# A causal depthwise convolution laid out as four time phases x 32 channels

### What does this kernel compute?

```python
def _conv_mixer(h, ctx, w_pw1, b_pw1, w_dw, b_dw, ln_g, ln_b, w_pw2, b_pw2):
    a = h @ w_pw1 + b_pw1                                        # (B, L, 2D)
    glu = a[..., :D_MODEL] * jax.nn.sigmoid(a[..., D_MODEL:])    # (B, L, D)
    full = jnp.concatenate([ctx.astype(glu.dtype), glu], axis=1) # (B, 30+L, D)
    conv = lax.conv_general_dilated(                             # 31 taps, one filter per channel
        full, w_dw[:, None, :].astype(full.dtype), window_strides=(1,), padding='VALID',
        dimension_numbers=('NWC', 'WIO', 'NWC'), feature_group_count=D_MODEL) + b_dw
    y = jax.nn.silu(_layernorm(conv, ln_g, ln_b))
    return y @ w_pw2 + b_pw2, full[:, -30:]
...
    # each layer: x += mixer(RMSNorm(x)); x += SwiGLU(RMSNorm(x)); one final RMSNorm
```

### Which lines change?

A chunk of 128 channels becomes four groups of 32; the partitions hold 4 time phases x 32 channels of one group, so that 31 taps become 9 shifts of a block weight matrix W9 (128 x 128, one diagonal 32 x 32 block for each pair of phases). The columns of a product are the 256 time steps of a phase in one half (1024 tokens) of the prompt. Tokens come in permuted within each 128, and the host undoes it at the end. Gated values are moved into the phase layout by 16 transfers for two chunks (shuffle_in), and back after the Silu by 32 (ln_job), all on SyncE's queue. The sample tokens' convolution goes to GpSimd (products) and VectorE (sums). The prompt goes through the mixer in two halves; within a half, pairs of chunks alternate between projection and convolution. LayerNorm of the first half runs during the second half; that of the second half runs during gate and up of the first feed-forward slice, 256 wide, for tiles 0 and 1. Weight blocks of this layer are 256 columns wide instead of 512. Later stages change in addresses and names, and the spatial weights are permuted.

```diff
-                    mms = [(cv[:, :n], DG[:, dslot, k, :], G[:, c, k:k + n]) for k in range(KW)]
...
-                mms = [(cv[:, :64], DG[:, dslot, k, :], GLUS[:, c, :, k:k + 4]) for k in range(KW)]
...
-                    op(POOL, lambda dslot=dslot, wsrc=wsrc, isrc=isrc: nc.gpsimd.tensor_tensor(
-                        out=DG[:, dslot, :, :], in0=isrc, in1=wsrc, op=ALU.mult), (IDBr, VECr), (DGr[dslot],))
...
+    def dma_batch(q, pairs, reads=(), writes=()):
+        _deps(q, reads, writes)
+        ent = bsems[dstate["b"] % len(bsems)]
...
+        for out, in_ in pairs:
+            q.e.dma_start(out=out, in_=in_).then_inc(ent[0], 16)
+            ent[1] += 16
...
+        def w9_fill(limit=10 ** 9):
...
+            while w9["built"] - w9["used"] < NW9 and w9["built"] < 2 * NG and k < limit:
...
+                out = W9[sl][:].rearrange("p s (q i) -> p (s q) i", q=NPH)
+                i0 = IDS[:].unsqueeze(1).broadcast_to([128, NSH * NPH, 32])
+                i1 = WV[:, g, :].unsqueeze(2).broadcast_to([128, NSH * NPH, 32])
+                op(POOL, lambda out=out, i0=i0, i1=i1: nc.gpsimd.tensor_tensor(out=out, in0=i0, in1=i1, op=ALU.mult),
+                   (IDSr, WVr), (W9r[sl],))
...
+        def shuffle_in(gb):
+            pairs = [(GA[gb][32 * q:32 * q + 32, :, b, 8:8 + HC], GST[gb][32 * b:32 * b + 32, :, q, :])
+                     for b in range(4) for q in range(NPH)]
+            dma_batch(SP, pairs, (GSTr[gb],), (GAr[gb],))
...
+        def conv_chunk(c, cc, gb):
+            for hb in range(2):
...
+                    for s in range(NSH):
+                        fns.append(lambda cv=cv, e=e, b=b, sl=sl, s=s: nc.tensor.matmul(
+                            cv[:, e * HC:(e + 1) * HC], W9[sl][:, s, :], GA[gb][:, cc, b, 8 - s:8 - s + HC],
+                            start=(s == 0), stop=(s == NSH - 1)))
...
+        def ln_job(h, c):
+            cs = CONV[:, 4 * c:4 * c + 4, :]
+            op(DVE, lambda: nc.vector.tensor_tensor(out=cs, in0=cs, in1=MEAN[:].unsqueeze(1).broadcast_to([128, 4, HC]),
+                                                    op=ALU.subtract), (MEANr,), (CONVr[c],))
...
+            for b in range(4):
+                g = 4 * c + b
+                op(ACT, lambda b=b, g=g: nc.scalar.activation(out=Y[:, c % 2, b, :], in_=CONV[:, g, :], func=AF.Silu,
+                                                              bias=vcol(V_PLNB, g), scale=vcol(V_PLNG, g)),
+                   (CONVr[c], VECr), (Yr,))
+            if c % 2 == 1:
...
+                pairs = [(hv[32 * b:32 * b + 32, k, :, q, :],
+                          Y[32 * q:32 * q + 32, k % 2, b, :].rearrange("p (t u) -> p t u", t=2))
+                         for k in (c - 1, c) for b in range(4) for q in range(NPH)]
+                dma_batch(SP, pairs, (Yr,), [HTr[k][t] for k in (c - 1, c) for t in (2 * h, 2 * h + 1)])
...
+        pair_pw1(1, 1, bjob)
+        pair_load(3)
+        pair_conv(1, 0, 1)
+        pair_pw1(1, 2, bjob)
...
+        pair_conv(1, 1, 1)
...
+        pair_conv(1, 3)
+        conv_fin()
+        norm_s2(1, V_FNG0)
...
+        jobs += [lambda c=c: ln_job(1, c) for c in range(8)]
+        run(2)
+        for t in (0, 1):
+            for j in range(2):
+                gu0(j, t)
+                run(2)
...
+        for t in (0, 1):
+            for m in range(8):
+                dn0(m, t)
+        for t in (2, 3):
+            for m in range(8):
+                pw2_unit(Pw[m // 2], RP[m // 2].res, m, t)
```

More of the change, by code:

```diff
@@ L319, in issue_block @@
             _commit(("D", ent[0], ent[1]), (), (r,))
[L321 to L335, removed]
+            if d[0] == "col" and d[2] is None:
+                dma(SP, sc_ap, dst, (r,), (wsc_res[key],))
@@ new lines, in load @@
+            return dst
+        O_RA, O_GST, O_GA, O_W9, O_SIG, O_CONV = 0, 16384, 24576, 33024, 46848, 50944
+        O_CC, O_MR, O_Y, O_G32B, O_G32, O_TAIL, O_HCV, O_CB4, O_MR4 = (
+            83712, 87808, 89856, 93952, 96000, 97024, 97536, 99584, 101632)
+        RA = [Slot(f"RA{i}", O_RA + 4096 * i, 2048, None) for i in range(4)]
+        GST = [at(f"GST{i}", [128, 2, NPH, HC], BF16, O_GST + 4096 * i) for i in range(2)]
+        GSTr = [Res(), Res()]
+        GA = [at(f"GA{i}", [128, 2, 4, 8 + HC], BF16, O_GA + 4224 * i) for i in range(2)]
@@ new lines, in build @@
+        GAr = [Res(), Res()]
+        GAHr = [Res(), Res()]
+        NW9 = 6
+        W9 = [at(f"W9_{i}", [128, NSH, 128], BF16, O_W9 + 2304 * i) for i in range(NW9)]
+        W9r = [Res() for _ in range(NW9)]
+        SIG = [at(f"SIG{i}", [128, 512], F32, O_SIG + 2048 * i) for i in range(2)]
+        SIGr = [Res(), Res()]
+        CONV = at("CONV", [128, NG, HC], F32, O_CONV)
+        CONVr = [None] * 8
+        CC = at("CC", [128, 4, 2, HC], BF16, O_CC)
+        CBr, CSQr = Res(), Res()
+        MEAN = at("MEAN", [128, HC], F32, O_MR)
@@ L347, in build @@
-        op(POOL, lambda: nc.gpsimd.memset(ONESM[:], 1.0 / 1024.0), (), (ONESMr,))
[L348 to L352, removed]
+        blocks = [(xp, i * 128, 128, i // 4, (i % 4) * 128) for i in range(16)] + [(xs, 0, 64, 4, 0)]
@@ new lines, in xdma, with xtrans @@
+        def xdma(bi, buf, bufr):
+            src, r0, n, t, c0 = blocks[bi]
+            dma(SP, buf[:n, :], src[r0:r0 + n, :], (), (bufr,))
+        def xtrans(bi, buf, bufr):
+            src, r0, n, t, c0 = blocks[bi]
+            tok0 = TILES[t][0] + c0
+            for half in range(2):
+                pb, pbr = bank()
+                fns = []
+                for j in range(4):
+                    c = half * 4 + j
+                    fns.append(lambda pb=pb, j=j, c=c: nc.tensor.transpose(
+                        pb[:, j * 128:j * 128 + n], buf[:n, c * 128:(c + 1) * 128], IDENT[:n, :n]))
+                pe_multi(fns, (bufr, IDENTr), (pbr,))
+                src_ap = pb[:].rearrange("p (j n) -> p j n", j=4)[:, :, :n]
+                dst_ap = XT[:, half * 4:half * 4 + 4, tok0:tok0 + n]
+                wr = [XTr[half * 4 + j][t] for j in range(4)]
+                if half == 0:
+                    op(ACT, lambda d=dst_ap, s=src_ap: nc.scalar.copy(out=d, in_=s), (pbr,), wr)
+                else:
+                    op(DVE, lambda d=dst_ap, s=src_ap: nc.vector.tensor_copy(out=d, in_=s), (pbr,), wr)
@@ new lines, in build, with blkA, blkG, blkP @@
+        for bi in range(4):
+            xdma(bi, XIN[bi], XINr[bi])
+        dma(SP, VEC[:], vecs_d[:, :], (), (VECr,))
+        def blkA(j):
+            return ("col", w_pw1, None, 256 * j, 256)
+        def blkG(j):
+            return ("col", w_pw1, None, 1024 + 256 * j, 256)
+        def blkP(j):
+            return ("col", w_pw2, None, 256 * j, 256)
+        wsw = [nc.alloc_semaphore("s_wv"), 0]
+        nc_w = nc.gpsimd.dma_start(out=WV[:], in_=wv_d.rearrange("p (g s) -> p g s", g=NG))
@@ new lines, in build @@
+        wsw[1] += 16
+        nc_w.then_inc(wsw[0], 16)
+        _commit(("D", wsw[0], 16), (), (WVr,))
+        A0 = load(RA[0], blkA(0))
+        G0 = load(RA[1], blkG(0))
+        for bi in range(4, 8):
+            xdma(bi, XIN[bi], XINr[bi])
+        XIN2 = [at(f"XINB{i}", [128, D], F32, 0) for i in range(0)]
+        XS_IN = at("XSIN", [128, D], F32, O_GST)
+        XS_INr = Res()
+        xdma(16, XS_IN, XS_INr)
+        A1 = load(RA[2], blkA(1))
+        G1 = load(RA[3], blkG(1))
+        op(POOL, lambda: nc.gpsimd.memset(ONESM[:], 1.0 / 1024.0), (), (ONESMr,))
@@ new lines, in build, with run @@
+        jobs = []
+        def run(n=1):
+            for _ in range(n):
+                if jobs:
+                    jobs.pop(0)()
+        dma(SP, ncs[:, 0:26, :], sc.rearrange("(b r) d -> b r d", r=30)[:, 4:30, :], (), (), is_out=True)
+        w9_fill(2)
+        for bi in range(4):
+            xtrans(bi, XIN[bi], XINr[bi])
+        norm_s1(0)
+        for blk in range(4):
+            dma(SP, XIN[blk][:120, :], sc[blk * 120:(blk + 1) * 120, :], (), (XINr[blk],))
+        for bi in range(4, 6):
+            xtrans(bi, XIN[bi], XINr[bi])
@@ new lines, in build, with xb2_alloc @@
+        norm_s2(0, V_CNG)
+        for bi in range(6, 8):
+            xtrans(bi, XIN[bi], XINr[bi])
+        norm_s1(1)
+        xtrans(16, XS_IN, XS_INr)
+        GSTr[0] = Res(fence([XS_INr]))
+        GLUSr = Res(fence(XINr[5:8]))
+        op(POOL, lambda: nc.gpsimd.memset(GLUS[:, :, :, 30:34], 0.0), (), (GLUSr,))
+        PRr = Res(fence([ONESFr]))
+        xb2 = {}
+        def xb2_alloc():
+            if xb2:
+                return
+            hb = HTH[1][:].rearrange("p c n -> p (c n)").bitcast(F32)
+            for i in range(4):
+                xb2[i] = (hb[:, 1024 * i:1024 * i + 1024], Res())
@@ new lines, in build, with x2_job @@
+        xb2_alloc()
+        for i in range(4):
+            xdma(8 + i, *xb2[i])
+        def x2_job(i):
+            bi = 8 + i
+            xtrans(bi, *xb2[i % 4])
+            if i < 4:
+                xdma(bi + 4, *xb2[i % 4])
+            if i == 7:
```

(232 more changed lines are left out.)

982 lines of the change are left out of this document (409 added, 573 removed).

### What did one profiled run look like?

How to read it: one execution, slowest core, us unless ns; L and a number is a source line. 1 busy time by engine, 2 the same in 40 slices (tenths; PEclk the granted TensorE clock), 3 DMA queues, 4 the chain that set the end, 5 groups by cost and what they waited for, 6 DMA issues and landing times.

```text
span 1989.9 us, 27100 instructions; the slowest of 8 cores (1982.9 to 1989.9 us)
## 1 busy us (share of the span) xinstructions
PE 1724.2 (87%) x9298; PEld 820.0 (41%) x9298; DVE 910.6 (46%) x1330; ACT 455.1 (23%) x685; POOL 311.9 (16%) x111
## 2 busy tenths in 40 slices
PE   4598897886884999999999799779899999999974
PEld 3243333333441344444444344334434444444434
DVE  2323545435315635253442676676552533515284
ACT  2232434334223110101111122223111011010123
POOL 0365444353230000000000101100100000000021
PEclk8698999998996899999999899889899999999986
DMA  8924210210213222141322265222440421212013
GB/s 220 171 73 85 80 32 17 85 42 10 76 26 68 28 37 43 22 64 17 48 43 43 43 127 170 85 85 81 63 64 1 64 41 25 43 22 43 1 43 132
DMA packets 100081, 122.64 MB, mean 62 GB/s; under 512 B 2895, under 2 KB 89039, under 8 KB 99921
## 3 DMA queue, kind: packets, MB, share of 16 engines
q0 software_dynamic: 43264, 47.19, 16.4%
q1 hardware_dynamic: 56689, 73.73, 12.0%
HBM read 146.22 MB, written 23.58 MB: 85 GB/s over the span
## 4 chain that ended last, share of the span: by engine, by line
PE 76%; DVE 12%; ACT 5%; issue 4%; DMA 3%; POOL 0%; DVEq 0%; ACTq 0%; SPq 0%
PE ps L172 73%; DVE RSTD L248 3%; DMA xin<-xp 2%; DVE CONV L634 1%; DVE HT L430 1%; DVE CONV L632 1%; DVE XT L770 1%; DVE RS L624 1%; ACT L246 1%; PE ps L441 1%; PE ps L374 1%; DMA y_p<-OUTTb 1%; DVE VB L924 1%; ACT RSTD L246 1%; ACT L573 1%
## 5 line engine op out<-in xcount | busy, mean ns | idle before, releaser
L172 PE MATMUL ps<-HT,ring 128*128 128x512 bf16 (+1 forms) x5120 | 948.0, 348 | 80.8 <-ACT HT L636 21.9
L172 PEld LDWEIGHTS ps<-HT,ring 128*128 128x128 bf16 x5120 | 437.7, 99 | 584.8 <-issue 117.9
L172 PE MATMUL ps<-HID,ring 128*128 128x512 bf16 (+1 forms) x1760 | 334.3, 347 | 26.3 <-DVE RSTD L248 11.5
L760 DVE TENSOR_TENSOR HID<-ps,SG 128x512 bf16<-128x512 f32 (+1 forms) x220 | 127.5, 596 | 491.6 <-PE ps L172 491.0
L770 DVE TENSOR_TENSOR XT<-ps,XT 128x512 f32<-128x512 f32 (+1 forms) x480 | 269.7, 594 | 52.4 <-DVE XT L770 40.0
L758 ACT ACTIVATE SG<-ps 128x512 f32<-128x512 f32 (+1 forms) x220 | 115.1, 524 | 780.4 <-PE ps L172 776.6
L172 PE MATMUL ps<-GA,DG 128*128 128x512 bf16 x992 | 238.7, 401 | 44.7 <-DVE RS L624 12.8
L599 POOL TENSOR_TENSOR DG<-IDB,VEC 128x3968 bf16<-128x3968 bf16 x32 | 219.1, 6853 | 250.8 <-PE ps L172 250.8
L172 PEld LDWEIGHTS ps<-HID,ring 128*128 128x128 bf16 x1760 | 150.7, 99 | 208.3 <-issue 56.6
L172 PEld LDWEIGHTS ps<-GA,DG 128*128 128x128 bf16 x992 | 99.7, 102 | 178.0 <-issue 75.1
L248 DVE RECIPROCAL RSTD<-RSTD 128x512 f32<-128x512 f32 (+1 forms) x25 | 69.8, 2792 | 116.7 <-ACT RSTD L246 116.7
(11 more groups left out here) (115 smaller groups left out, 895.6 us busy)
## 6 DMA issues: line engine op xcount, KB each, us to landing
ring<-wsc_pw SPq DMA_DIRECT2D x18, 1024.0 KB, 7.6
ring<-wsc_in SPq DMA_DIRECT2D x12, 1024.0 KB, 5.7
ring<-w_gate POOLq DMA_DIRECT2D x10, 1024.0 KB, 10.3
ring<-w_up POOLq DMA_DIRECT2D x10, 1024.0 KB, 12.1
ring<-w_down POOLq DMA_DIRECT2D x10, 1024.0 KB, 16.7
xin<-xp SPq DMA_DIRECT2D x16, 512.0 KB
ring<-w_pw POOLq DMA_DIRECT2D x6, 1024.0 KB, 18.1
wsc_pw<-ring SPq DMA_DIRECT2D x6, 1024.0 KB
```

The costliest lines, as they stand in the source:

```text
L172: fns.append(lambda o=o, l=l, r=r, i=i: nc.tensor.matmul(o, l, r, start=(i == 0), stop=(i == n - 1)))
L760: op(DVE, lambda sg=sg, ub=ub, n=n, j=j, t0=t0: nc.vector.tensor_tensor(out=HID[:, j, t0:t0 + n], in0=ub[:, :n], in1=sg[:, :n], op=ALU.mul ...
```

### What were the times without the change?

| | before |
|---|---|
| median of 3 runs (lowest to highest) | 1993.02 us (1992.91 to 2114.05) |
| profiled execution | 1991.76 us |
| its span on the slowest core | 1989.9 us |
| TensorE busy | 1724.2 us (87%) |
| VectorE busy | 910.6 us (46%) |
| ScalarE busy | 455.1 us (23%) |
| GpSimd busy | 311.9 us (16%) |
| share of the chain that ended last, TensorE | 76% |

### What happened to the run time?

Slower: a run takes 1.8% more time than it did.

The changed kernel is slower: 2030.67 us (median of 10 runs) against 1993.11 us of the kernel before; the ratio is 1.0184, with a 95% interval of 1.0173 to 1.0196, so 1.8% longer. Some executions of a kernel take longer at a lower granted clock and are mostly left out of the ratios, but beside the two experiments that write the Silu in place three of the kernel before, at 2020 to 2022 us, were counted, so these two are also set against 1993.11 us. The profiled execution's slowest core has a span of 2027.7 us (1989.9 before).

A forecast was written before the change was run, and what follows sets the result against it. Up to about 640 us TensorE was taken to bound the convolution layer, mostly by the depthwise convolution. 1993 - 184 (TensorE) + 32 + 35 (exposed shuffles) - 22 - 20 (waits) = 1834 us; predicted 1830, range 1770 to 1895.

The forecast's parts named there:

- the output shuffles' price: Moving Silu results back from buffer Y: 32 us exposed in the first half, 35 us in the tail.
- The history's chain: Sample tokens' convolution: forecast only as 248 products, 11.3 us, leaving TensorE; no cost given for GpSimd or VectorE.
- waits that were to go: TensorE's waits: the old tail's 21.89 us, and perhaps 20 of 27.1 us of input wait.
- The first step that failed: SyncE's queue, output shuffles: 16 small transfers issue in 5.80 us, so a batch of 32 holds it about 11.6 us.
- The second step that failed: Tail after the last convolution: about 4 x 15 us against some 25 us of feed-forward work, 35 us exposed.
- The third: Sample tokens' convolution: 248 products, 11.3 us, leave TensorE; no other term for it in the sum.
- Blocks at 2.23 us each: GpSimd's weight blocks: 1152 elements instead of 3968, about 2.0 us each, claimed to keep up.
- TensorE's saving: Convolution layer: 173 us less from fewer, narrower products plus 11.3 us of sample tokens, about -184 us on the path.
- The start and the old tail: Convolution layer's ends: perhaps 20 of 27.1 us input wait goes, and the old tail's wait of 21.89 us.
- The rival that was named: All 139 us of issue and 16 landings of about 4 us open, first-half waits stay: about 2012 us; within 2% 0.05.
- the prediction's terms without any shuffle cost: Whole kernel: 1993 less 184 TensorE work, 22 old tail wait and 20 input wait, without the 32 and 35 exposed.

### Why was the prediction wrong?

The main cause of the loss: the convolution's results return to token order in 256 small transfers, which SyncE's queue issues at 0.64 us each, from one buffer that ScalarE fills again only after a whole batch has landed. With 16 straight transfers of the same bytes in their place, and nothing else changed, the kernel took 1929.92 us instead of 2030.67, which is less than the 1993.11 us before the change. The sample tokens' history on GpSimd and VectorE cost another 41 us: 1989.85 us without it, 1885.37 us without both.

The forecast of 1834 us was missed by 197 us, and the output shuffles' price is the smaller part of that. They had been given 67 us (32 in the first half, 35 in the tail) and cost at least 100.8: 34 us. The history's chain had no term: 41 us, or 45 with what the two gain only together (145.3 us). The rest, about 118 us, is there without either: with straight transfers and no history the kernel took 1885.37 us, where the other terms of the forecast give 1767. It lies in a smaller saving of TensorE and in waits that were to go or had been put at nothing; the last points below go through it.

- **The first step that failed: the price of the output shuffles.** That a batch holds the buffer, ScalarE and then TensorE was foreseen; its size was not. The prediction took 5.80 us for 16 small transfers, 0.36 us each, from stores of four rows to DRAM, and so 11.6 us for a batch of 32 and a tail of 4 x 15 us. The shuffle's transfers took 0.64 us each, a batch 20.5 us and a cycle 27.4 us (Silu 5.5, issue 20.5, landing 1.8). With two chunks in one transfer, twice the bytes and half the transfers, one issue still took 0.60 us, the cycle fell to 17.3 us and the kernel to 1968.9 us: in this range the price is per transfer.
- **The second step that failed: the cover.** Some 25 us of feed-forward work were to hide part of the tail, leaving 35 us open. But the Silu of that work stands behind the Silu into Y in ScalarE's queue, so TensorE idled for 95 us between 545 and 649 us. Straight transfers shortened the tail by 73.1 us. With each pair's results in a place of its own, ScalarE was free, yet TensorE still waited 54.09 us at the end for what stood in SyncE's queue (1982.19 us). For the first half 32 us were forecast and 27.8 came back with straight transfers; as a batch there took 20.5 us and not 11.6, that agreement is partly luck.
- **The shape of it in the profile.** SyncE's queue issued for 102.67 us from 543 us on, with gaps of some 7 us between the batches, while the DMA engines' busy share was 0.11 and 0.14 (550 to 600, 600 to 650 us). The Trainium skill, Perfetto Trace Analysis, section on what "DMA-bound" means, has this as the second of three limits: the issuing engine's track is solid, and that time is the making of descriptors, not the movement of data. The trace agrees that moving the bytes is not what takes the time: 0.64 us for 16 KB and, with two chunks in one transfer and each pair in a place of its own, 0.63 for 32 KB (64 transfers in 40.51 us). What the queue does in that time no run here shows.
- **The third: a term that was missing, the sample tokens' chain.** The sample tokens entered the sum only as 11.3 us taken from TensorE. Their 16 products on GpSimd (2.03 us each) and sums on VectorE (1.19 us) follow one another, 3.6 us for a step, ahead of the weight blocks in GpSimd's queue and of the gate's multiplications in VectorE's. TensorE waited 11.83 and 20.03 us for weight blocks. Blocks at 2.23 us each would have kept up, as forecast: in the run without the history these two waits were 1.45 and 0.58 us.
- **TensorE's saving came out smaller.** 184 us were forecast; busy time fell by about 154 (1724.2 to about 1570). The convolution itself gave 173 us of it (238.7 + 11.3 before, 76.9 after, where 66 were forecast); the other products took some 19 us more. Where TensorE had been waiting they ran slower: 18 products of the convolution took 4.00 us right after the wait of 20.03 us against 2.13 in a busy stretch, and the layer's products of 512 columns with weights in RA took a mean of 415 ns against 385 for those in RB later on. The granted clock was 0.50 from 550 to 650 us, the lower of TensorE's two levels (1.2 GHz).

```profile
550.00:600.00 50.00, 3.07 (x12) 1.49 (x12) 6.70 (x7) 10.56 (x18) 0.00 (x0) 0.50 0.11 19
600.00:650.00 50.00, 5.49 (x13) 1.39 (x14) 8.15 (x10) 7.96 (x14) 0.00 (x0) 0.50 0.14 23
```

(The changed kernel by windows: busy us of TensorE, its weight loads, VectorE, ScalarE and GpSimd, each with its count; granted clock, DMA share, GB/s.)

- **The start and the old tail gave next to nothing back.** 20 us of input wait and a wait of 21.89 us before the second projection were to go. The first projection began at 52.91 us instead of 84.32, but the other half's transposes and the sample tokens' work only moved behind it: in the first 150 us TensorE was busy for 77.6 us (14.77 + 35.88 + 26.99), before for 95.4. In the new tail TensorE waits behind LayerNorm instead: even with straight transfers 6.87, 6.49 and 6.35 us.
- **The rival that was named** put all of the transfers' issue and landing on the path and kept the old waits, about 2012 us. That is within 2% of before, as is the time measured (1.8% longer); the prediction gave this 0.05, and 0.02 to slower by more. It came near in number only: at 0.64 us a transfer, 384 of them take 246 us rather than 139, but with 16 straight transfers in place of 256 only 100.8 us came back.
- **What stays open.** By the prediction's terms without any shuffle cost (1993 - 184 - 22 - 20) the kernel would take 1767 us; with straight transfers and no history it took 1885. About 30 us of that are TensorE's smaller saving. The start and the tail, above, were to give 42. Between 258 and 370 us of that run TensorE still waits about 65 us, in pieces of up to 17 us, for LayerNorm of the first half and the sample tokens' remaining chain in VectorE's and ScalarE's queues; that was read from the trace and not tried by itself, and the parts do not add up exactly, since the kernel before had waits for LayerNorm too. Issuing part of the shuffles from another engine's queue was not tried either.

### What carries over to other kernels?

Price small transfers by their number, from a row of transfers of the same kind, and multiply by how often they must follow one another; then ask who waits for the buffer they leave from. If a layout change needs a shuffle, lay its source out so that one transfer carries as much as it can, and give each batch a place of its own: here that took the kernel from 2030.67 to 1941.18 us, against 1993.11 us before the change, with the whole computation kept. Work put in as cover helps only if its own operations don't stand behind the waiting ones in an engine's queue; the same goes for a small store in a transfer queue, behind 128 shuffles here. And when a price is corrected, count how much of the miss it explains: here 34 of 197 us.

### What did the hardware show that was not expected?

The issue of a transfer between two tiles on the chip took a median of 0.60 us on SyncE's queue for 16 KB and 32 KB over 32 partitions, and 0.56 us for 256 KB over 128 partitions (the straight transfers), so bytes and partitions hardly matter for these. Transfers with DRAM at one end had no single price: in the kernel before, stores of 16 KB in four rows took 0.32 us, loads of 512 KB 0.33 and transfers of 0.5 KB 0.63 (medians); in the changed kernel the stores took 0.27 and the loads 0.51 to 0.59. What sets the price was not tried.
